# Sums of h for the joint heads split into three fp32r passes, and the merge stage reordered around them

### What does this kernel compute?

```python
h = rmsnorm(x, norm_pre_mix)
xa, ga, q, fz, vi, og, gate_a, gate_b = split(h @ w_in)
ya = rg_lru(causal_dwconv(xa), ...) * gelu(ga)
ob = hgrn2(q, fz, vi, lb)                    # per head: scores of the tokens, times the values vi
yb = rmsnorm_per_head(ob) * silu(og)
za, zb = ya @ w_branch_a, yb @ w_branch_b
mix = sigmoid(gate_a) * za + sigmoid(gate_b) * zb
x = x + rmsnorm(mix @ w_out)
x = x + rmsnorm(convffn(rmsnorm(x)))
```

### What does the change do?

The scores of the joint heads and h are split into high and low fp32r parts by ScalarE (copies) and VectorE (subtractions) behind the last xa; each sum is made in three fp32r passes, with three banks in turn instead of two. The first half of za runs right after the last xa, before head 7's scores; sum 0 follows, the other sums wait for head 7's scores to be read. VectorE takes the subtractions and `state(7)` ahead of `conv(7)`. The rest of za follows the joint product; zb's own rounds run ahead of its halo rounds. The residual's tiles move to the place of half of h, and slots laid over other tensors are ranked by when these are done with.

```diff
-SLOTS = [..., ["gBb"], ["v1"]]
+SLOTS = [..., ["gBb"], ["zaa", "v1"]]
-for _f in ("zaa", "zba", "zab", "zbb", "outa", "outb"):
+for _f in ("zab", "zba", "zbb", "outa", "outb"):
...
-JOIN = {R_V: "v1a", R_V2: "v1a", ... R_H3: f"P{HEADS - 1}", R_H4: f"P{HEADS - 1}", R_LRU: f"P{HEADS - 1}", ...}
+JOIN = {R_V: "sums", R_L: "recurrence", ... R_H3: "sums", R_H4: "sums", R_LRU: "gates", R_LRU_TOO: "gates"}
+    rank = {**TILE, "gates": TILE["za1a"] + 0.3, "sums": TILE["za1a"] + 0.6, "recurrence": TILE["v1b"] + 0.5}
...
-        h_acc = [bank[b][:, 0:JW] for b in (B_OWN, B_HALO)]
+        h_acc = [bank[b][:, 0:JW] for b in (B_FZ, B_KT, B_S)]
...
-                if n == TILE["up2a"]:
-                    sp.wait_ge(ya_ready, HEADS)
-                    sp.wait_ge(tile_done, TILE["v1b"] + 1)
+                if n == TILE["up3a"]:
+                    sp.wait_ge(h_sum_done, KD)
+                    sp.wait_ge(o_done, KT)
...
+            def tokens_hi():                                   # ScalarE
+                act.wait_ge(att_ready, HEADS - 1)
+                act.wait_ge(pre_ready, HEADS - 1)
+                act.wait_ge(tile_done, LAST_P + 1)
+                A(a_hi[:, :, :], a_joint[...], ACT.Copy).then_inc(a_hi_ready, 1)
+                for c in range(4):
+                    part = (slice(None), slice(None), slice(QUART * c, QUART * c + QUART))
+                    A(h_tok_hi[part], h_tok[part], ACT.Copy).then_inc(tok_hi_ready, 1)
...
                 if j == HEADS - 1:
+                    tokens_hi()
                     h_sum_copy(0)
+                    h_sum_copy(1)
...
-            h_sum_copy(1)
             h_sum_copy(2)
             h_sum_copy(3)
...
+            def tokens_lo():                                   # VectorE
+                dve.wait_ge(a_hi_ready, 1)
+                V.tensor_tensor(a_lo, a_joint, a_hi, ALU.subtract).then_inc(a_lo_ready, 1)
+                for c in range(4):
+                    dve.wait_ge(tok_hi_ready, c + 1)
+                    V.tensor_tensor(h_tok_lo[part], h_tok[part], h_tok_hi[part], ALU.subtract).then_inc(tok_lo_ready, 1)
...
+                if j == HEADS - 1:
+                    tokens_lo()
+                    state(j)
                 conv(j)
                 xc_split(j)
                 if j:
                     recur(j - 1)
...
-                state(j)
+                if j < HEADS - 1:
+                    state(j)
...
             def h_summed(k):
-                if k >= 2:
-                    pe.wait_ge(h_sum_read, k - 1)
+                if k >= 3:
+                    pe.wait_ge(h_sum_read, k - 2)
+                if k % 2 == 0:
+                    pe.wait_ge(tok_lo_ready, k // 2 + 1)
                 for t in range(NT):
-                    ins = MM(h_acc[k % 2], h_tok[:, t, P * k:P * k + P], a_joint[:, t, :, :], ...)
+                    MM(acc, h_tok_hi[:, t, chans], a_hi[:, t, :], start=t == 0, stop=False)
+                    MM(acc, h_tok_hi[:, t, chans], a_lo[:, t, :], start=False, stop=False)
+                for t in range(NT):
+                    ins = MM(acc, h_tok_lo[:, t, chans], a_hi[:, t, :], start=False, stop=t == NT - 1)
                 ins.then_inc(h_sum_done, 1)
...
             pe.wait_ge(own_read, READ["gB~"])
-            for k in range(KT):
+            own_rounds(zaa, ya, 0, bank[2], True, False)
+            halo_rounds(zaa, ya, 0, za_halo, True, False).then_inc(tile_done, 2)
+            attend(HEADS - 1)
+            pe.wait_ge(sg_ready, HEADS)
+            pe.wait_ge(o_read, KT - 1)
+            pe.wait_ge(a_lo_ready, 1)
+            h_summed(0)
+            pe.wait_ge(pre_ready, HEADS)
+            pe.wait_ge(att_ready, HEADS)
+            for k in range(1, KT):
                 h_summed(k)
-            attend(HEADS - 1)
             pe.wait_ge(conv_step, LRU_TAPS * HEADS)
             gate(HEADS - 1)
             for k in range(KT, KD):
                 h_summed(k)
             outputs(HEADS - 1)
             joint_outputs([TILE["v1a"], TILE["v1b"]])
-            (za first half, zb first half, za second half but its last block, ...)
+            own_rounds(zab, ya, KT, bank[2], False, True).then_inc(za_own, 1)
+            joint_summed()
+            halo_rounds(zab, ya, KT, za_halo, False, True).then_inc(tile_done, 2)
+            own_rounds(zba, yb, 0, bank[0], True, False)
+            own_rounds(zbb, yb, KT, bank[0], False, True).then_inc(zb_own, 1)
+            halo_rounds(zba, yb, 0, zb_halo, False, False).then_inc(tile_done, 2)
+            halo_rounds(zbb, yb, KT, zb_halo, False, False, range(KT - 1))
```

More of the change, by code:

```diff
@@ L38 @@
 PARTS = 2
-SLOTS = [["gaa", "gab"], ["oga"], ["ogb"], ["gAa"], ["gAb"], ["gBa"], ["gBb"], ["v1"]]
+SLOTS = [["gaa", "gab"], ["oga"], ["ogb"], ["gAa"], ["gAb"], ["gBa"], ["gBb"], ["zaa", "v1"]]
 DIRECT = [0, 1, 2, 7]
@@ L103 @@
 GELU_S = 0.7978845608028654
-R_V, R_V2, R_PART0, R_PART0_TOO, R_PART1, R_PART1_TOO, R_H, R_H2, R_H3, R_H4, R_LRU, R_LRU_TOO = range(RING, RING + 12)
+R_V, R_L, R_PART0, R_PART0_TOO, R_PART1, R_PART1_TOO, R_H, R_H2, R_H3, R_H4, R_LRU, R_LRU_TOO = range(RING, RING + 12)
 MORE_RING = RING + 12
-JOIN = {R_V: "v1a", R_V2: "v1a", R_PART0: f"P{HEADS - 2}", R_PART0_TOO: f"P{HEADS - 2}", R_PART1: f"P{HEADS - 1}",
-        R_PART1_TOO: f"P{HEADS - 1}", R_H: "v1b", R_H2: "v1b", R_H3: f"P{HEADS - 1}", R_H4: f"P{HEADS - 1}",
-        R_LRU: f"P{HEADS - 1}", R_LRU_TOO: f"P{HEADS - 1}"}
+JOIN = {R_V: "sums", R_L: "recurrence", R_PART0: f"P{HEADS - 2}", R_PART0_TOO: f"P{HEADS - 2}", R_PART1: f"P{HEADS - 1}",
+        R_PART1_TOO: f"P{HEADS - 1}", R_H: "v1b", R_H2: "v1b", R_H3: "sums", R_H4: "sums", R_LRU: "gates", R_LRU_TOO: "gates"}
 def free_after(n):
@@ L124, in place_raw @@
 def place_raw():
-    free = [(-2, s) for s in range(RING)] + [(TILE[name], s) for s, name in JOIN.items()]
+    rank = {**TILE, "gates": TILE["za1a"] + 0.3, "sums": TILE["za1a"] + 0.6, "recurrence": TILE["v1b"] + 0.5}
+    free = [(-2, s) for s in range(RING)] + [(rank[name], s) for s, name in JOIN.items()]
     slot, prior, arrival, last, count = {}, {}, {}, {}, {}
@@ L254, in layer @@
         a_pre = new("a_pre", [P, NT, M])
+        off_a = top[0]
         a_joint = new("a_joint", [P, NT, len(JOINT), M])
@@ L257, in layer @@
         h_sum = at("h_sum", [P, KD, len(JOINT), M], F32, off_h)
+        a_lo = at("a_lo", [P, NT, JW], F32R, off_a)
+        a_hi = at("a_hi", [P, NT, JW], F32R, off_h + size([P, KD, JW]))
+        h_tok_lo = at("h_tok_lo", [P, NT, D], F32R, off_v)
+        h_tok_hi = at("h_tok_hi", [P, NT, D], F32R, off_h + 2 * WT * 4)
         off_xc = top[0]
@@ L275, in layer @@
         lru_w = at("lru_w", [P, HEADS, 2, P], F32, off_l)
-        res, res_end = over(off_l)
+        res, res_end = over(off_v + WT * 4)
         x_own = res("x_own", [P, HALF])
@@ L280, in layer @@
         g_postf = res("g_postf", [P, HALF])
-        assert res_end[0] <= top[0]
-        g_pref = at("g_pref", [P, HALF + QUART], F32, off_vt)
+        g_pref = res("g_pref", [P, HALF + QUART])
+        assert res_end[0] <= off_vt + size([P, KT, NT, P])
         early, _ = over(off_xc)
@@ L297, in layer @@
         assert tail_end[0] <= off_l
-        for s in range(2):
-            w_raw.append(at(f"w_raw{R_V + s}", [P, WT], F32, off_v + WT * 4 * s))
+        w_raw.append(at(f"w_raw{R_V}", [P, WT], F32, off_v))
+        w_raw.append(at(f"w_raw{R_L}", [P, WT], F32, off_l))
         for s in range(2 * PARTS):
@@ L364, in layer @@
         att_ready = sem("att_ready")
+        a_hi_ready = sem("a_hi_ready")
+        a_lo_ready = sem("a_lo_ready")
+        tok_hi_ready = sem("tok_hi_ready")
+        tok_lo_ready = sem("tok_lo_ready")
         h_sum_done = sem("h_sum_done")
@@ L475, in tile @@
                     sp.wait_ge(tile_done, m + 1)
-                elif slot in (R_V, R_V2):
+                elif slot in (R_V, R_H3, R_H4):
                     sp.wait_ge(h_sum_done, KD)
+                elif slot == R_L:
+                    sp.wait_ge(ya_ready, HEADS)
                 elif slot in (R_H, R_H2):
@@ L481, in tile @@
                     sp.wait_ge(tile_done, TILE[f"P{HEADS - 2}"] + 1)
-                elif slot in (R_PART1, R_PART1_TOO, R_H3, R_H4):
+                elif slot in (R_PART1, R_PART1_TOO):
                     sp.wait_ge(tile_done, LAST_P + 1)
@@ L715, in o_joint_log @@
                 A(o_rs_joint, o_sum_joint, ACT.Ln, bias=col(eps_col, 0), scale=1.0 / P).then_inc(o_ln, 1)
+            def tokens_hi():
+                act.wait_ge(att_ready, HEADS - 1)
+                act.wait_ge(pre_ready, HEADS - 1)
+                act.wait_ge(tile_done, LAST_P + 1)
+                A(a_hi[:, :, :], a_joint[:, :, :, :].rearrange("p t a m -> p t (a m)"), ACT.Copy).then_inc(a_hi_ready, 1)
+                for c in range(4):
+                    part = (slice(None), slice(None), slice(QUART * c, QUART * c + QUART))
+                    A(h_tok_hi[part], h_tok[part], ACT.Copy).then_inc(tok_hi_ready, 1)
             def h_sum_copy(k):
```

(47 more changed lines are left out.)

### What did one profiled run look like?

The page is one execution under the profiler, slowest core; times in us unless marked ns, Lnnn a source line. Parts: engine busy times, 40 slices in busy tenths (PEclk is TensorE's granted clock), DMA queues, the critical chain, the costliest instruction groups (busy, mean ns, idle before and its releaser), DMA issues.

```text
span 357.3 us, 6816 instructions; the slowest of 8 cores (356.2 to 357.3 us)
## 1 busy us (share of the span) xinstructions
PE 346.8 (97%) x2847; PEld 210.9 (59%) x2847; DVE 175.9 (49%) x371; ACT 140.8 (39%) x242; POOL 43.3 (12%) x81
## 2 busy tenths in 40 slices
PE   6899999999999999999999999999999999999993
PEld 3778557378585867667685878853343544336331
DVE  2665644406868475776958772301431255423701
ACT  3562531037484654756563556210011432223211
POOL 2001003107032040505031211000000000000000
PEclk9999999999999999999999999999999999999998
DMA  7999999678373708264553999759999999999931
GB/s 193 302 324 266 337 335 302 223 190 282 115 239 116 238 3 272 82 214 141 172 182 105 277 329 321 263 138 229 303 307 321 354 316 345 334 336 339 342 157 29
DMA packets 13505, 86.43 MB, mean 242 GB/s; under 512 B 1697, under 2 KB 2209, under 8 KB 3490
## 3 DMA queue, kind: packets, MB, share of 16 engines
q1 hardware_dynamic: 13474, 86.00, 75.6%
HBM read 85.73 MB, written 0.26 MB: 241 GB/s over the span
## 4 chain that ended last, share of the span: by engine, by line
PE 88%; DMA 4%; ACT 3%; DVE 3%; issue 1%; SPq 0%; ACTq 0%
PE bank L1281 26%; PE bank L1291 13%; PE bank L1373 8%; PE bank L1377 8%; PE bank L1374 8%; PE bank L1662 5%; DMA w_raw<-weights_dram 4%; PE bank L1474 2%; PE bank L1270 2%; PE bank L1435 2%; PE bank L1462 2%; PE bank L1265 2%; PE bank L1266 2%; PE bank L1385 1%; PE bank L1423 1%; PE bank L1644 1%
## 5 line engine op out<-in xcount | busy, mean ns | idle before, releaser
L1373 PE MATMUL bank<-h_hi,w_hi 128*128 128x512 f32 x128 | 51.8, 405 | 0.0
L1374 PE MATMUL bank<-h_lo,w_hi 128*128 128x512 f32 x128 | 50.4, 394 | 0.0
L1281 PE MATMUL bank<-w_raw,g_f 128*32 128x512 f32 x320 | 36.3, 594 | 0.0
L1281 PE MATMUL bank<-w_raw,h_own 128*32 128x512 f32 x320 | 36.0, 595 | 0.0
L1377 PE MATMUL bank<-h_hi,w_lo 128*128 128x512 f32 x128 | 32.4, 395 | 0.0
L1373 PEld LDWEIGHTS bank<-h_hi,w_hi 128*128 128x128 f32 x128 | 24.1, 188 | 6.3 <-issue 0.4
L1377 PEld LDWEIGHTS bank<-h_hi,w_lo 128*128 128x128 f32 x128 | 24.1, 188 | 5.7
L1374 PEld LDWEIGHTS bank<-h_lo,w_hi 128*128 128x128 f32 x128 | 24.1, 188 | 5.1
L893 DVE TENSOR_TENSOR w_lo<-w_raw,w_hi 128x2048 fp32r<-128x2048 f32 x10 | 22.9, 2285 | 4.9 <-ACT w_hi L600 4.9
L1021 DVE SCALAR_TENSOR_TENSOR xc<-bank,pv,xc 128x512 f32<-128x512 f32 (+3 forms) x32 | 23.9, 747 | 2.7 <-PE bank L1377 1.9
L574 POOL TENSOR_TENSOR k_t<-k_t,f_t 128x445 f32<-128x445 f32 x8 | 7.9, 988 | 133.2 <-DVE f_t L1001 133.2
(11 more groups left out here) (233 smaller groups left out, 547.3 us busy)
## 6 DMA issues: line engine op xcount, KB each, us to landing
w_raw<-weights_dram SPq DMA_DIRECT2D x77, 1024.0 KB, 15.5
x_in<-x_dram SPq DMA_DIRECT2D x4, 512.0 KB, 12.4
lru_w<-lru_w_dram SPq DMA_DIRECT2D x1, 1024.0 KB, 23.0
valid<-there_dram SPq DMA_DIRECT2D x1, 256.0 KB, 25.2
x_own<-x_dram SPq DMA_DIRECT2D x2, 128.0 KB, 10.9
g_post<-gains_dram SPq DMA_DIRECT2D x2, 128.0 KB, 7.9
g_pref<-gains_dram SPq DMA_DIRECT2D x2, 128.0 KB, 5.9
g_postf<-gains_dram SPq DMA_DIRECT2D x2, 128.0 KB, 26.9
```

The source lines that it names most:

```text
L1281: ins = MM(acc[Q * q:Q * q + Q, :], x[:, k0 + k, t:t + Q], w_raw[RAW_SLOT[tiles[q // 2]]][:, HALF * k:HALF * k + HALF], start=first and k ...
L1373: MM(psum, part_of(w_hi, k), h_hi[:, k, :], start=k == 0, stop=False)
L1374: MM(psum, part_of(w_hi, k), h_lo[:, k, :], start=False, stop=False)
```

### How fast was the old version?

| | |
|---|---|
| median of 3 runs | 358.33 us (358.12 to 358.58) |
| the profiled execution | 359.04 us, span 357.3 us on its slowest core |
| TensorE (PE) busy | 346.8 us, 97% |
| VectorE (DVE) / ScalarE (ACT) busy | 175.9 us / 140.8 us |
| 207.5 to 227 us: PE, DVE, ACT busy | 18.47, 10.15, 11.23 of 19.5 us |
| 227 to 237.5 us: PE busy, DMA share | 10.5 of 10.5 us, 0.36 |
| weights | 1 MB tiles, 15.5 us from issue to landing (median) |

### Did it help?

Change in run time: -0.75%.

| | before | after |
|---|---|---|
| median | 358.33 us | 355.9 us |
| ratio, 95% interval | | 0.9925 (0.9911 to 0.9939) |
| span of core 5 in the profiled execution | 357.3 us | 353.1 us |
| last root of head 6 to the joint product (core 5) | 18.87 us | 21.48 us |
| joint product to the output projection (core 5) | 29.76 us | 24.51 us |

A forecast was written before the change was run, and what follows sets the result against it. TensorE was taken as nearly always busy before the joint product; with the splits, a ScalarE/VectorE chain would set its start. 3.1 us later minus 5.4 us removed behind it gives -2.3 us: 356.1 us, range 354.8 to 358.2.

The forecast's parts named there:

- The joint product was to start 3.1 us later: After the serial chain behind xc_hi, the joint product was to start near 230.2 us instead of 227.15, 3.1 us later.
- The copy xc_hi: High-part copy of head 7's convolution, at 211.29 us before, was forecast to move to about 219.8 us.
- the last subtraction: VectorE's five subtractions for the splits of h and scores, about 5.9 us in all, were to end near 216.0 us.
- head 7's scores and convolution: On VectorE, only after the subtractions: scores 0.6 us and convolution 3.1 us.
- Behind xc_hi the chain: Two table loads of 1.28 us, gate, sigmoids, logarithms, root and the last copy of a sum: about 10.4 us.
- 5.43 us were to go from behind the joint product: za's first half, 3.57 + 1.86 = 5.43 us, was to leave the path behind the joint product for the splits' stretch.
- The sums were to take 11 to 12.5 us: Eight sums of h on TensorE: from 64 records, 14 us, to 96 short ones, 11 to 12.5 us.
- The z order was to move work without removing any: Behind the joint product, the new z order was to move TensorE work without removing any.
- the sums, cheaper or not, hide under that chain: Ahead of the joint product, the sums were to hide under the serial chain whether or not they got cheaper.
- a convolution held up longer: Slower case, chance 0.12: splits or ScalarE's in-order copies delay the convolution over 2.3 us more; joint product after 233, about 359.2 us.

### Why was the prediction right, and where one step missed?

The change gains 2.4 us by the medians, 2.7 us by the ratio that other kernels are compared by, because za's first half, 5.4 us of TensorE work, moved from behind the joint product into a stretch that the splits of h made only 2.6 us longer. With za's first half put back behind it, all else kept, the kernel took 362.86 us beside 358.89 for the kernel before: the splits alone lose. With za ahead and the sums in float32, without splits, it took 357.52 us beside the same 358.89: that alone gains 1.5 of the 2.7 us, and the splits add the rest.

- The joint product was to start 3.1 us later; it starts 2.61 us later, counted from the start of the last root of head 6's recurrence, a point that both kernels have. The copy xc_hi, the high part of head 7's convolution, moved by 7.9 us against that root, where 8.5 had been forecast: the last subtraction ended 7.44 us behind the root's start, not 7.7, and head 7's scores and convolution took 3.45 us behind it, not 3.8. Behind xc_hi the chain took 10.6 us, against 10.4 forecast.
- 5.43 us were to go from behind the joint product; 5.25 did. Part of the closeness is luck: this error of 0.2 us and the 0.5 us at the joint product's start go against each other.
- The sums were to take 11 to 12.5 us; they take 11.7.
- The z order was to move work without removing any, and that held: with all of za behind the joint product the way from it to the output projection took 29.67 us in the new order and 29.76 us in the old.
- The step that missed: "the sums, cheaper or not, hide under that chain", the chain of splits, convolution and recurrence. At their new price they hide: without one of the three passes the joint product started 20.98 us behind the start of the first copy of the splits, against 20.94. At the old price they would not: TensorE is idle for only 0.6 of the 22 us from the start of za's first half to the joint product (206 to 228), and in float32 the sums take 14.4 us instead of 11.7. In the kernel with float32 sums and no splits TensorE paced the stretch without a gap, 22.81 us from the root of head 6 to the joint product against 21.48. So za's 5.4 us found room in about equal parts by the 2.7 us that the sums gave up and by the 2.6 us that the stretch grew. Nor are hidden sums free to drop: the kernel without one pass took 365.39 us, since TensorE, idle for 4.1 us of the 15 ahead of the joint product, ran most of the joint product at half clock.

Named as the way to end slower was a convolution held up longer, with a joint product at 233 us and a time of about 359.2; by the forecast's own terms, 358.33 + 5.85 - 5.43, that start gives 358.8. The nearer danger was the clock, at which the forecast did not look: the splits without za's first half leave TensorE idle for 3.5 us, its clock falls to half within the stretch, and that kernel took 1.5 us more than moving za accounts for. That the clock held on seven of eight cores in the profiled execution of the changed kernel was luck as far as the forecast goes. Core 1 lost it from 229.9 to 243.6 us and ended 6 us behind the others, although it had been idle for only 0.45 us of 213 to 228; why is open.

The granted clock is 1.00 or 0.50 in every window read here that lies wholly on one side of a change. The Trainium skill, "TensorE: Matmul & The Clock Gate", section "What's actually happening", states two settings, 1.2 and 2.4 GHz, chosen by how busy the engine has lately been. The traces agree on the two levels, and the falls behind 3.5 and 4.1 us of idle time fit the choice; the fall on core 1 behind 0.45 us is not explained by the idle time seen.

### What carries over to other kernels?

When a change lets the chain pass from TensorE to the other engines, move independent matmuls from behind the chain into the gap: here 5.4 us moved, and 2.7 us of their room came from cheaper sums in the same stretch. Before taking matmuls out of a stretch that TensorE doesn't set, look at how much idle time stays and what the granted clock does behind it; work that hides may be keeping the clock. And judge parts of a change together: here the splits lose without za's move (362.86 us beside 358.89 before) and gain 1.3 us with it.

### What did the hardware show that was not expected?

Leaving out 3.9 us of matmuls that were off the chain, one of the three passes of the sums, cost 9 us. On core 5, 4.1 us of idle time, in gaps spread over 15 us, was followed by half clock from 228 us to 248.5, while TensorE worked without a pause; on the eight cores it lasted 14 to 20 us. On each of them the joint product, matmuls of 66 columns, ended at half clock, and full clock came back 1.9 to 4.9 us after za's second half had followed it. With za's first half put back behind the joint product, 3.5 us of idle time in one piece on core 5 was followed by some 3 us of half clock there and by up to 10 us on other cores. Matmuls of the identity, which compute nothing, ahead of each sum gave the clock back on 27 of 32 cores over four executions. A float32 matmul of 264 columns took two records of 0.2225 us and an fp32r one 0.122 us, so three fp32r passes take 0.82 of a float32 product.
